# Sample attention with the probabilities as the stationary operand, alternating half-array products, and a new order at the end of layer 1's attention

## The diff under test

- Values of the samples: the turned probabilities (64 columns a sample) become the stationary operand and the pages of values (128 columns) move; the two samples of a pair alternate, into rows 0 to 63 and 64 to 127 of one bank. The product is no longer turned the right way, so its 128x128 result is divided by the row sums on VectorE (`weighed`), turned by one more product and copied into `mix1T`.
- The division of the 128x2056 probabilities is gone; the turning of a pair now follows the exponential directly. Sums and maxima have a column for each pair.
- Scores of the samples, scores and value products of the prompt, and the prompt's indexer products are issued alternately for the two halves of the array, where before one half's products came one after another.
- The end of layer 1's attention is reordered: a mask goes into the middle of a projection part, the turning of the last pair goes ahead of the third pair's values, the last pair's values ahead of the turned rows, the samples' projection ahead of the logits, and squares and norms go tile by tile.
- Smaller: some semaphores are signalled once for two instructions, a buffer of turned rows moves by 16 words.

```diff
         LAST16 = ZB + KEYS + 2 * PAST + 2 * DA
+        weighed = at(REP + 4 * P, P)
+        WEIGHED_T = (0, 1, 2, 7)
         assert LAST16 + P <= WORDS
...
                 load_values(b)
-            rsqrt(rstd[:, 0:2], ms[:, 0:2], 2, 9)
-            rsqrt(rstd[:, 2:3], ms[:, 2:3], 1, 10)
+            for i in range(3):
+                rsqrt(rstd[:, i:i + 1], ms[:, i:i + 1], 1, 9 + i)
             pool.wait_ge(sem("back_added"), 6 * NE)
...
                 act.wait_ge(sem("nmx_ready"), q + 1)
-                act.activation(probs[q % 2], probs[q % 2], ACT.Exp, bias=nmx[:, 0:1], scale=HD ** -0.5,
-                               accum_out=sums[:, 0:1]).then_inc(sem("exp_ready"), 1)
+                act.activation(probs[q % 2], probs[q % 2], ACT.Exp, bias=nmx[:, q:q + 1], scale=HD ** -0.5,
+                               accum_out=sums[:, q:q + 1]).then_inc(sem("exp_ready"), 1)
 
...
 
-            act.wait_ge(sem("x_ready"), 18)
             for i in range(2):
+                act.wait_ge(sem("x_ready"), 16 + 2 * i)
                 squares3(i)
...
             act.wait_ge(sem("xn_ready"), 12)
+            act.wait_ge(sem("xnT_mm"), 23)
             act.activation(x_hi[:, 2, :], xn3[2], ACT.Copy).then_inc(sem("x3_hi"), 1)
...
             for i in range(2):
-                for h in range(4):
-                    ins = mm(bank(3 + 2 * i + h // 2)[:, 256 * (h % 2):256 * (h % 2) + 256], qiT[0:64, h, P * i:P * i + P],
-                             kkT[0:64, 1, 0:SEQ], True, True)
+                for h in (0, 2, 1, 3):
+                    half = slice(64 * (h // 2), 64 * (h // 2) + 64)
+                    ins = mm(bank(3 + 2 * i + h // 2)[:, 256 * (h % 2):256 * (h % 2) + 256], qiT[half, h, P * i:P * i + P],
+                             kkT[half, 1, 0:SEQ], True, True)
                 ins.then_inc(sem("idx_p_mm"), 1)
...
                 pe.wait_ge(sem("kT_ready"), 8 * TURNS_K.index(q) + 8)
-                for b in (2 * q, 2 * q + 1):
-                    r0 = 64 * (b % 2)
-                    for c in range(4):
-                        if n and b % 2 == 0 and c % 2 == 0:
-                            pe.wait_ge(sem("s_kept"), 2 * n - 1 + c // 2)
+                pair = [(b, 64 * (b % 2)) for b in (2 * q, 2 * q + 1)]
+                for c in range(4):
+                    if n and c % 2 == 0:
+                        pe.wait_ge(sem("s_kept"), 2 * n - 1 + c // 2)
+                    for b, r0 in pair:
                         mm(bank(c)[r0:r0 + 64, :], q_blk[:, b, :], k_T[b][:, 512 * c:512 * c + 512], True, True)
+                for b, r0 in pair:
                     ins = mm(bank(7)[r0:r0 + 64, 0:NT], q_blk[:, b, :], kkT[:, 0, SEQ + NT * b:SEQ + NT * b + NT], True, True)
                 ins.then_inc(sem("scores_mm"), 1)
 
             def scores_prompt(i):
 
-                for h in range(8):
-                    if i and h % 4 == 0:
-                        pe.wait_ge(sem("s_kept"), 1 + h // 4)
+                if i:
+                    pe.wait_ge(sem("s_kept"), 2)
+                for h in (0, 4, 1, 5, 2, 6, 3, 7):
                     g, r = h // 4, h % 4
...
                     pe.wait_ge(sem("att_ready"), 1)
-                for h in range(8):
-                    g, r = h // 4, h % 4
+                for r in range(4):
                     for kc in range(2):
-                        ins = mm(bank(6)[64 * g:64 * g + 64, r * P:(r + 1) * P], v_tok[:, kc, 64 * g:64 * g + 64],
-                                 probs_pT[:, h, kc, :], kc == 0, kc == 1)
+                        for g in range(2):
+                            ins = mm(bank(6)[64 * g:64 * g + 64, r * P:(r + 1) * P], v_tok[:, kc, 64 * g:64 * g + 64],
+                                     probs_pT[:, 4 * g + r, kc, :], kc == 0, kc == 1)
                 ins.then_inc(sem("pv_p_mm"), 1)
...
 
-            def out_part(i, h, b_, parts_):
+            def out_part(i, h, b_, within=lambda: None, after=CA):
 
                 t0, n = TILES[i][1:]
-                steps = [(part, k) for part in parts_ for k in range(CA)]
+                steps = [(part, k) for part in range(2) for k in range(CA)]
                 for at_, (part, k) in enumerate(steps):
+                    if at_ == after:
+                        within()
                     ins = mm(bank(b_)[0:n, :], mix1T[:, CA * part + k, t0:t0 + n], out_piece(h, part)[:, k, :],
...
 
-                pe.wait_ge(sem("probs_ready"), q + 1)
+                pe.wait_ge(sem("exp_ready"), q + 1)
                 for g in range(5):
...
                 if q:
-                    pe.wait_ge(sem("att_s_ready"), 4 * q)
+                    pe.wait_ge(sem("weighed_ready"), q)
                 else:
                     pe.wait_ge(sem("v_new_in"), 16 * NB)
                 pe.wait_ge(*values_in(PAIRS[q]))
-                for b in (2 * PAIRS[q], 2 * PAIRS[q] + 1):
-                    r0 = 64 * (b % 2)
-                    for j in range(NPG):
-                        mm(bank(7)[:, r0:r0 + 64], v_pages[b][:, j, :], many[:, j, r0:r0 + 64], j == 0, False)
-                    mm(bank(7)[:, r0:r0 + 64], v_new[0:NT, b, :], last[0:NT, r0:r0 + 64], False, True
+                pair = [(b, 64 * (b % 2)) for b in (2 * PAIRS[q], 2 * PAIRS[q] + 1)]
+                for j in range(NPG):
+                    for b, r0 in pair:
+                        mm(bank(7)[r0:r0 + 64, 0:P], many[:, j, r0:r0 + 64], v_pages[b][:, j, :], j == 0, False)
+                for b, r0 in pair:
+                    mm(bank(7)[r0:r0 + 64, 0:P], last[0:NT, r0:r0 + 64], v_new[0:NT, b, :], False, True
                        ).then_inc(sem("pv_mm"), 1)
+
+            def turn_weighed(q):
+
+                pe.wait_ge(sem("weighed_ready"), q + 1)
+                pe.wait_ge(sem("nmx_ready"), 4)
+                pe.transpose(bank(WEIGHED_T[q])[:, 0:P], weighed, ident).then_inc(sem("weighedT_mm"), 1)
 
...
             pe.wait_ge(sem("x_ready"), 14)
-            out_part(0, 0, 4, (0, 1))
+            out_part(0, 0, 4)
             turn_pair(0)
-            out_part(0, 1, 7, (0, 1))
+            out_part(0, 1, 7)
             turn_pair(1)
             mask(2)
             pe.wait_ge(sem("x_ready"), 16)
             weigh_pair(0)
-            out_part(1, 0, 4, (0, 1))
+            out_part(1, 0, 4, lambda: mask(3), 2)
+            turn_weighed(0)
             turn_pair(2)
-            mask(3)
             weigh_pair(1)
+            turn_pair(3)
+            turn_weighed(1)
+            weigh_pair(2)
             pe.wait_ge(sem("x_ready"), 17)
-            out_part(1, 1, 4, (0, 1))
-            turn_pair(3)
-            weigh_pair(2)
+            out_part(1, 1, 4, lambda: turn_weighed(2))
+            weigh_pair(3)
             pe.wait_ge(sem("nmx_ready"), 4)
             turn_x(0)
+            turn_weighed(3)
             turn_x(1)
-            weigh_pair(3)
+            pe.wait_ge(sem("att_s_ready"), 16)
+            pe.wait_ge(sem("x_ready"), 18)
+            out_sample(0)
             pe.wait_ge(sem("pt_ready"), 20)
             logits_of(0)
             logits_of(1)
-            pe.wait_ge(sem("att_s_ready"), 16)
-            pe.wait_ge(sem("x_ready"), 18)
-            out_sample(0)
             pe.wait_ge(sem("x_ready"), 20)
...
                 own.wait()
-                own.link(dve.reduce_max(mx[:, 0:1], p, AX))
-                dve.tensor_scalar(nmx[:, 0:1], mx[:, 0:1], -HD ** -0.5, None, ALU.mult).then_inc(sem("nmx_ready"), 1)
+                own.link(dve.reduce_max(mx[:, q:q + 1], p, AX))
+                dve.tensor_scalar(nmx[:, q:q + 1], mx[:, q:q + 1], -HD ** -0.5, None, ALU.mult).then_inc(sem("nmx_ready"), 1)
 
             def share(q):
 
                 dve.wait_ge(sem("exp_ready"), q + 1)
-                own.link(dve.reciprocal(rsum[:, 0:1], sums[:, 0:1]))
-                dve.tensor_scalar(probs[q % 2], probs[q % 2], rsum[:, 0:1], None, ALU.mult).then_inc(sem("probs_ready"), 1)
+                own.link(dve.reciprocal(rsum[:, q:q + 1], sums[:, q:q + 1]))
+                if q:
+                    dve.wait_ge(sem("weighedT_mm"), q)
+                dve.wait_ge(sem("pv_mm"), 2 * q + 2)
+                dve.tensor_scalar(weighed, bank(7)[:, 0:P], rsum[:, q:q + 1], None, ALU.mult).then_inc(sem("weighed_ready"), 1)
 
             def attended(q):
 
-                dve.wait_ge(sem("pv_mm"), 2 * q + 2)
+                dve.wait_ge(sem("weighedT_mm"), q + 1)
                 for b in range(2):
                     for g in range(2):
                         t0 = SEQ + NT * (2 * PAIRS[q] + b)
+                        c0 = 64 * b + 32 * g
                         dve.tensor_copy(mix1T[64 * g:64 * g + 64, 0:4, t0:t0 + NT],
-                                        bank(7)[64 * g:64 * g + 64, 64 * b + 32 * g:64 * b + 32 * g + 32].rearrange("p (r t) -> p r t", r=4)
+                                        bank(WEIGHED_T[q])[64 * g:64 * g + 64, c0:c0 + 32].rearrange("p (r t) -> p r t", r=4)
```

(47 more changed lines are left out.)

## What the kernel has to compute

```python
def sparse_attend(q, k_sel, v_sel, valid):
    b, t = q.shape[:2]
    qg = q.reshape(b, t, N_KV, N_HEADS // N_KV, HEAD_DIM)
    s = jnp.einsum('btgrd,btkgd->btgrk', qg, k_sel).astype(F32) * (HEAD_DIM ** -0.5)
    s = jnp.where(valid[:, :, None, None, :], s, NEG)
    pr = jax.nn.softmax(s, axis=-1).astype(v_sel.dtype)
    o = jnp.einsum('btgrk,btkgd->btgrd', pr, v_sel)
    return o.reshape(b, t, N_HEADS * HEAD_DIM)
...
        xs = xs + jnp.concatenate([att, dm], axis=-1) @ o_w_out[i]
        xp = xp + moe_swiglu(rms_norm(xp, o_norm_ffn[i]), o_w_router[i], o_b_router[i],
                             o_we_gate[i], o_we_up[i], o_we_down[i])
```

## Where the time went without the edit

| what | value |
|---|---|
| time, median of 3 runs (lowest to highest) | 1756.64 us (1755.87 to 1756.79) |
| the profiled execution's own time | 1757.57 us |
| span of the profile | 1755.9 us |
| TensorE busy | 1638.1 us, 93% |
| VectorE, ScalarE, GpSimd busy | 1212.5, 838.8, 134.0 us |
| bytes moved by DMA | 385.81 MB, mean 220 GB/s |
| chain that ended last | TensorE 84%, VectorE 10%, ScalarE 3% |

### One profiled run, no edit

The page is one execution under the profiler, slowest core; times in us unless marked ns, Lnnn a source line. Parts: engine busy times, 40 slices in busy tenths (PEclk is TensorE's granted clock), DMA queues, the critical chain, the costliest instruction groups (busy, mean ns, idle before and its releaser), DMA issues.

```text
span 1755.9 us, 21722 instructions
## 1 busy us (share of the span) xinstructions
PE 1638.1 (93%) x8040; PEld 1273.8 (73%) x8040; DVE 1212.5 (69%) x1543; ACT 838.8 (48%) x878; POOL 134.0 (8%) x215
## 2 busy tenths in 40 slices
PE   5999999699999899879979999999999999999994
PEld 4664745599999656554658888888888888888883
DVE  1598543554444469964348888788888888788883
ACT  2013530233332231452227776767767676776761
POOL 3001111000000002626200000000000000000000
PEclk9999699899999999989969999999999999999997
DMA  9430314555552323542137999999999999999991
GB/s 291 145 97 9 96 61 132 180 168 169 175 160 84 119 90 93 167 103 71 57 137 291 346 394 318 324 326 376 354 314 348 321 386 317 331 351 343 376 317 50
DMA packets 174468, 385.81 MB, mean 220 GB/s; under 512 B 29574, under 2 KB 78855, under 8 KB 174234
## 3 DMA queue, kind: packets, MB, share of 16 engines
q1 hardware_dynamic: 166674, 367.78, 59.9%
q0 software_dynamic: 7696, 16.69, 3.5%
HBM read 377.55 MB, written 7.19 MB: 219 GB/s over the span
## 4 chain that ended last, share of the span: by engine, by line
PE 84%; DVE 10%; ACT 3%; issue 1%; DMA 1%; POOL 1%; POOLq 0%; DVEq 0%; ACTq 0%
PE psum L1391 78%; DVE zone L2724 2%; DVE zone L2723 2%; ACT arena L946 1%; PE psum L2122 1%; DVE parts L2906 1%; DMA arena<-state_conv_b 1%; PE psum L1554 1%; PE psum L1399 0%; PE psum L1592 0%; DVE zone L2604 0%; PE psum L1600 0%; DVE zone L2603 0%; DVE arena L2950 0%; ACT parts L1318 0%
## 5 line engine op out<-in xcount | busy, mean ns | idle before, releaser
L1391 PE MATMUL psum<-parts 128*128 128x512 f32 (+2 forms) x5076 | 1035.2, 366 | 19.9 <-DVE parts L2508 8.3
L1391 PEld LDWEIGHTS psum<-parts 128*128 128x128 f32 x5076 | 868.2, 188 | 174.3 <-issue 16.3
L2906 DVE TENSOR_TENSOR parts<-arena,parts 128x2048 fp32r<-128x2048 f32 (+1 forms) x280 | 603.7, 2168 | 107.2 <-ACT parts L1318 105.9
L1318 ACT ACTIVATE parts<-arena 128x2048 fp32r<-128x2048 f32 (+1 forms) x280 | 509.5, 1822 | 219.6 <-PE psum L1391 211.0
L1391 PE MATMUL psum<-arena 128*128 128x320 f32 (+13 forms) x1312 | 316.1, 407 | 9.4 <-DVE zone L2706 4.6
L1391 PEld LDWEIGHTS psum<-arena 128*128 128x128 f32 (+3 forms) x1312 | 200.6, 187 | 115.2 <-issue 60.3
L1391 PE MATMUL psum<-arena,zone 128*128 128x512 f32 (+7 forms) x510 | 131.7, 504 | 3.5 <-ACT arena L946 1.4
L1117 ACT ACTIVATE parts<-arena 128x1024 fp32r<-128x1024 f32 x66 | 67.4, 1057 | 98.8 <-PE psum L1391 98.8
L1391 PEld LDWEIGHTS psum<-arena,zone 128*128 128x128 f32 (+4 forms) x510 | 66.6, 183 | 56.3 <-issue 50.8
L946 ACT ACTIVATE arena<-psum 128x512 f32<-128x512 f32 (+6 forms) x108 | 58.5, 590 | 87.4 <-PE psum L1994 31.4
L2508 DVE TENSOR_TENSOR parts<-arena,parts 128x1024 fp32r<-128x1024 f32 x66 | 78.6, 1223 | 22.2 <-ACT parts L1117 22.2
(11 more groups left out here) (390 smaller groups left out, 920.1 us busy)
## 6 DMA issues: line engine op xcount, KB each, us to landing
arena<-o_we_down SPq DMA_DIRECT2D x88, 1024.0 KB, 5.6
arena<-o_we_gate SPq DMA_DIRECT2D x64, 1024.0 KB, 6.2
arena<-o_we_up SPq DMA_DIRECT2D x64, 1024.0 KB, 5.4
arena<-o_we_gate SPq DMA_DIRECT2D x32, 768.0 KB, 4.3
arena<-o_we_up SPq DMA_DIRECT2D x32, 768.0 KB, 4.3
arena<-e_w_in SPq DMA_DIRECT2D x7, 2048.0 KB, 20.2
arena<-e_w_gate SPq DMA_DIRECT2D x11, 1024.0 KB, 5.4
arena<-e_w_up SPq DMA_DIRECT2D x11, 1024.0 KB, 8.0
```

Of the source, the lines that this page charges most:

```text
L1318: act.activation(hi_piece(i, words), raw_piece(i, words), ACT.Copy).then_inc(behind("piece_hi"), 1)
L1391: return pe.matmul(dst, w, m, start=start, stop=stop)
L2906: dve.tensor_tensor(lo_piece(i, words), raw_piece(i, words), hi_piece(i, words).bitcast(F32), ALU.subtract).then_inc(behind("piece_lo"), 1)
```

## On the chip

| | before | after |
|---|---|---|
| time, median | 1756.72 us (4 runs, 1755.87 to 1757.61) | 1717.3 us (4 runs, 1715.89 to 1719.24) |
| span of the profile | 1755.9 us | 1717.6 us |
| TensorE busy | 1638.1 us | 1599.1 us |

The account below looks back on a forecast made before the run. It took TensorE as the main bound from 735 us on, experts included. Its terms, 9 + 1.5 + 16 - 1.5 + 5 + 2 = 32 us, gave 1724.6, predicted as 1725 us, 1711 to 1739.

Parts of the forecast that it names:

- the tail: End of layer 1's attention: 5 us of the samples' last norm hidden, and 2 us for the first tile's earlier norm.
- The bound: From 735 us on, mainly TensorE up to the experts, also TensorE-bound; savings at layer 1's attention end reach the program's end.
- Half-array products side by side: Samples' value products in layer 1's attention: two run side by side, a pair about 4 us; four pairs save about 16.
- Scores: Layer 1's attention: alternating halves, a pair falls from 6.37 to about 3.7 us; 9 us counted for four pairs.
- Four more transposes: Samples' values in layer 1's attention: four extra transposes with their waits give back 1.5 us.
- a lower granted clock: Where TensorE waits more, a lower clock could take back some of the saving; no size given.
- The order of logits and projection: Last norm of the samples: prompt's logits behind the samples' projection hide 5 us of 8.8 us nearly idle TensorE.
- The norm of the first tile: End of layer 1's attention: the earlier norm of the first tile saves 2 us.
- The way to the other side: Value products stay at 7 us, VectorE round trip stalls each pair 2 to 3 us: about 1762 us; slower, chance 0.03.

## Afterwards

### Why the prediction was right

The kernel is 39.4 us faster (1756.72 to 1717.3), because three things at the end of layer 1's attention became shorter: the four pairs' value products by 16.8 us, the tail (from 872.83 us before and 849.40 after to the last logits, without the last pair's values in it) by 12.3, and the alternating scores and prompt products by 9.7. The prediction was 1725 us, between 1711 and 1739, from a sum of 32 us. Most of the 7.4 us that it came out too small lie in one term, the tail.

**The bound.** It said that this stretch is bound by TensorE and that a saving there reaches the end. It does, but for one pair of scores (below): the experts took 829.25 us before and 830.19 after, though they began 39.2 us earlier.

**Half-array products side by side.** It took from the 32-column indexer products that products in different column groups overlap, and gave the values 16 us. From the start of a pair to the start of what follows, the four pairs took 32.9 us in all before and 16.1 after. In the trace after, the products of the two samples start in couples about 6 ns apart, and the next couple 103 ns later. With the new operands but one sample's products behind the other's, they start 109 ns apart, a pair took 7.99 us as before, alternating 4.01, and the stretch grew by 15.94 us. So the exchange of stationary and moving operand saves nothing by itself; it makes the output 64 rows wide, so that two samples fit beside each other, and that saves all. Two readings were loose and did no harm. The price for a record in turn, 105 ns, was low (117 measured), but the alternating form was what it counted. And the indexer's records take 84 ns each, less than a quarter of the 444 ns of a full-width record with as many moving columns, so more than four products ran at once there: they use both halves of the rows too. That row alone doesn't give the factor of two column halves; the experiment does. The Trainium skill's page "TensorEngine Tiling (Array Packing)", under Performance Considerations, names this very step for a moving operand of at most 64: swap stationary and streaming, and tile the columns twofold. The trace agrees, with 8.0 to 4.0 us, twofold for a pair.

**Scores.** It counted 9 us for four pairs of scores and 1.5 for the prompt's values. Split at the marks, the four pairs gave 3.3, 0.2, 2.5 and 2.6 us, 8.6 in all, and the prompt's second value products 1.1. The second pair gave nothing because VectorE was next, a limit that the prediction had allowed for: behind that pair the chain of waits before ran over ScalarE, and after it runs over VectorE's choice of keys (from 757.99 us; L2739 and L2740 are its MAX8 and MATCH_REPLACE8) and only then over ScalarE. Here is the chain before, then after:

```profile
768.20 1.83 ACT arena L946 x2
770.03 3.18 ACT zone L1239 x8
773.25 3.79 PE psum L1894 x16
```

```profile
759.33 1.30 DVE zone L2740 x2
...
766.10 3.31 ACT zone L1241 x8
769.46 3.79 PE psum L1899 x16
```

With the alternation of scores and prompt products alone in the old kernel, the stretch up to the prompt's projection fell by 13.0 us and the kernel took 1745.32 us; in the changed kernel the stretch fell by 11.56. Most of the difference are the prompt's second value products, 1.98 us with the alternation alone and 3.68 in the changed kernel, where the granted clock was 0.50 all through them. Of the 11.56, 1.85 us lie behind the scores, where a projection part of unchanged instructions took 3.65 in place of 6.19 us. That part's own gain is 2.5 us, but TensorE then waited 1.61 us for VectorE's mask. The prediction had no term for it, and it hangs on the clock of the moment: this part is luck.

**Four more transposes.** It gave back 1.5 us. They are about 0.3 us each on TensorE, and none has an idle time before it, since the division on VectorE in front of each was done while TensorE made other products; the last division, 0.35 us, delays the second tile's norm a little. From the prompt's first projection part to the tail, without the values, the kernel took 0.8 us longer than before.

**The step that was mis-sized: the tail.** It counted 5 us for the samples' norm hidden behind the logits and 2 for the earlier norm of the first tile, 7 in all, and feared that a lower granted clock would take some back. The tail gave 12.3. TensorE's timeline of this tail before:

```profile
876.17 3.65 PE L2019 MATMUL psum<-arena 128*128 128x128 f32 x16 [3.35 <-DVE arena L2826]
879.61 4.08 PE L1391 MATMUL psum<-arena 128*128 128x64 f32 x32
...
888.06 10.63 PE L1391 MATMUL psum<-arena,zone 128*128 128x8 f32 x48
905.92 1.09 PE L2019 MATMUL psum<-arena,zone 64*128 64x64 f32 x8 [7.23 <-DVE zone L2826]
```

- The order of logits and projection, for which it counted 5 us. Logits and samples' projection stood on the path with 10.7 us (888.06 to 898.74); now the projection stands there alone with 3.7, and the logits run while the samples' norm is made. With the projection put back behind the logits the stretch grew by 6.43 us. That is 7.0 us less, of which the logits are 4.6 and the projection itself 2.4 (6.06 to 3.66 us, by the clock, see below). The norm's own way, from the end of the projection to the last logits, went from 8.8 to 7.4 us; a VectorE memset of 0.91 us (L2849) that stood on it comes earlier now.
- The norm of the first tile, for which it counted 2 us. Before, TensorE waited 3.35 us for the norms of both tiles and then turned the rows in 3.44 us (876.17 to 879.61), 6.8 us in all; after, the two tiles take 2.9 us with one transpose between them (853.41 to 856.28). But the earlier norm alone did not do it. With the last pair's values put back behind the turned rows, and the norms still tile by tile, wait and turned rows took 6.7 us again, and the stretch grew by 6.43 us. The values in front of the rows hide the wait; the prediction had given that place no price.
- With both put back it grew by 12.22 us, about as much as the tail had gained.

The clock is a part of this, and here it gave, where the prediction feared that it would take. The samples' projection took 6.06 us before and 3.66 after, so 2.4 of the 12.3 us at least.

By windows of 5 us, before and then after (us, PE busy, PEld busy, DVE busy, ACT busy, POOL busy, granted clock, DMA share, GB/s):

```profile
875.00:880.00 5.00, 3.83 (x19) 3.86 (x19) 4.44 (x6) 2.12 (x2) 0.00 (x0) 0.50 1.01 410
...
890.00:895.00 5.00, 5.00 (x23) 3.38 (x24) 0.00 (x0) 0.00 (x0) 0.00 (x0) 0.57 0.02 7
```

```profile
850.00:855.00 5.00, 4.62 (x71) 4.03 (x67) 3.03 (x7) 2.21 (x3) 1.12 (x2) 1.00 1.03 414
855.00:860.00 5.00, 4.74 (x25) 2.07 (x26) 4.42 (x15) 1.07 (x1) 0.00 (x0) 1.00 0.91 359
```

Before, the clock was at its lower level, 1.2 GHz, from 873.62 to 880.44 us (the turned rows) and from 890.68 to 897.51 (most of the samples' projection); after, both fall into windows of full clock, 2.4 GHz. The page "TensorE: Matmul & The Clock Gate" of the Trainium skill, Part 1, says that the throttled state is the default and that activity lifts it. The trace agrees in the first case: the clock fell in the 3.35 us wait and rose again when the turned rows had been made. The second fall came without a wait: TensorE was busy all of 880 to 890 and was making the logits, whose products move 8 columns.

**The way to the other side** did not come: it assumed that switching halves at every product hides nothing and that each pair stalls on VectorE's division and one more transpose for 2 to 3 us. The couples of records show the first wrong, and TensorE's own products fill the time of the second. Where nothing fills it, with the last pair's values behind the turned rows, TensorE waited 0.58 us for the division and 0.94 for the copies.

### What to carry to other kernels

Where a product leaves half of the array idle, look for a second one for the other half and issue the two alternately; if the operands do not give a half-wide output, exchanging them can, even at the price of one more transpose. Then order the products so that each round trip over the other engines (norm, division, copies) has products behind it that do not need it. Price a wait of TensorE with what follows it too, since the next products may run at half the clock: here the samples' projection cost 6.06 or 3.66 us by its place. And when a saving is forecast on one engine, look at what the other engines do in the same time: one of the four pairs of scores saved nothing, as VectorE was next.

### What was not expected of the hardware

The same instructions in an untouched stretch of layer 0 took 9.85 us before and 9.74 after, and 9.95 to 10.24 in three other traces, but 5.66 and 5.64 in two. The granted clock between 200 and 250 us was 0.92 in these two and 0.78 to 0.88 in the others, and all that followed came 6.3 to 6.6 us earlier in the two than in the kernel after. The kernel with the samples' projection put back ran between 1715.75 us, at a mean granted clock of 0.966, and 1728.87, at 0.955, while the kernel before stayed within 1754.44 and 1758.32 over all its runs. What decides the clock of such a stretch in one execution stays open. Nor does the clock fall in waits alone: in the kernel before (at 890.68 us), with the projection put back (852.74) and with both orders put back (860.27) it fell while TensorE was busy with the logits and their 8 moving columns, and the projection behind them ran slower. Effects of a few us are therefore read better between two marks of one trace than from a few whole times.
